# Gate and up blocks of a gated MLP with high and low activations side by side in one matmul, a bank per output block, in the order gate, up, down

### Which function is being tuned?

```python
def conv_ffn(h, w_up, conv_w, conv_b, w_down):     # h (1, 256, 2048), w_up (2048, 2 * 5632)
    u = h @ w_up
    u = lax.conv_general_dilated(                  # causal depthwise convolution, width 3
        u, conv_w[:, None, :], window_strides=(1,), padding=[(CONV_WIDTH - 1, 0)],
        dimension_numbers=('NWC', 'WIO', 'NWC'), feature_group_count=2 * D_FF) + conv_b
    gate, up = jnp.split(u, 2, axis=-1)
    return (jax.nn.silu(gate) * up) @ w_down       # w_down (5632, 2048)
...
        h = h + conv_ffn(rmsnorm(h, norm_ffn[i]), ffn_w_up[i], ffn_conv_w[i], ffn_conv_b[i], ffn_w_down[i])
```

### Which lines change?

The high and the low activations lie next to each other in one tensor `xx`. In the gate and up blocks the two matmuls with the high weights become one of 512 columns; the matmul with the low weights keeps 256 columns and adds to the first half of the same bank. Each of the four output blocks takes a bank of its own, so a gate block fills PA and PB and an up block PC and PD. ScalarE copies the second halves of the banks to `u_sb`, VectorE adds the first halves and then scales by `rstd`. A step now runs gate, up, down of the step before; the down block writes to PA and PB. The sum of squares for the norm is multiplied ahead of the fourth unit of the first gate block, and was behind that block. The order of the weight loads follows. The other stages keep their matmuls.

```diff
-        xhi = sb("xhi", [P, CH, SEQ], F32R)
-        xlo = sb("xlo", [P, CH, SEQ], F32R)
+        xx = sb("xx", [P, CH, 2, SEQ], F32R)
+        xhi, xlo = xx[:, :, 0], xx[:, :, 1]
...
+        GATE_BANKS = [p[:, 512 * i:512 * i + 512] for p in (PA, PB) for i in range(2)]
+        UP_BANKS = [p[:, 512 * i:512 * i + 512] for p in (PC, PD) for i in range(2)]
...
+        def wide_unit(pe, b4, j, banks, kq, added=None, count=None):
+            s = j % SLOTS
+            pe.wait_ge(lo_ready, b4 * 4 + j + 1)
+            for m in range(4):
+                if m == 2 and added is not None:
+                    pe.wait_ge(added, count)
+                for k in range(4):
+                    w, c = slice(m * P, (m + 1) * P), 4 * kq + k
+                    pe.matmul(banks[m], whi[:, s, k, w], xx[:, c].rearrange("p a t -> p (a t)"),
+                              start=c == 0, stop=False, skip_group_check=True)
+                    ins = pe.matmul(banks[m][:, 0:SEQ], wlo[:, s, k, w], xhi[:, c], start=False,
+                                    stop=c == CH - 1, skip_group_check=True)
             return ins
...
-                with pe.Fori(1, FF_STEPS - 1) as i:
-                    b4 = i * 3 + (B_FF[l] - 1)
-                    gate(i, b4, 0)
-                    down(i - 1, b4, 4, ohi, olo)
-                    up(i, b4, 8)
...
+                def step(i, b4, after_down):
+                    if after_down:
+                        pe.wait_ge(s["h_added"], i * 4 - 5)
+                        wide_unit(pe, b4, 0, GATE_BANKS, 0, s["h_added"], i * 4 - 4).then_inc(units_used, 1)
+                    else:
+                        pe.wait_ge(s["summed"], 1)
+                        wide_unit(pe, b4, 0, GATE_BANKS, 0).then_inc(units_used, 1)
+                    in_block(b4, 0, GATE_BANKS, 1)
+                    pe.wait_ge(s["summed"], i * 2)
+                    in_block(b4, 4, UP_BANKS)
+                    pe.wait_ge(s["summed"], i * 2 + 1)
+                    down(i - 1, b4, 8, ohi, olo, pair[0:2])
...
+                for kq in range(KQ):
+                    pe.wait_ge(x_lo, 4 * X_FFN[l] + kq + 1)
+                    if kq == KQ - 1:
+                        ssq_matmul(pe, R_FFN[l])
+                    wide_unit(pe, B_FF[l], kq, GATE_BANKS, kq).then_inc(units_used, 1)
...
+                def low_part(n, done, p):
+                    if not isinstance(n, int) or n > 0:
+                        act.wait_ge(s["third_tap"], n)
+                    act.wait_ge(units_used, done)
+                    for i in range(2):
+                        src = p[i][:].rearrange("p (m a t) -> p m a t", m=2, a=2)[:, :, 1]
+                        ins = act.activation(u_sb[:, 2 * i:2 * i + 2], src, ACT.Copy)
+                    ins.then_inc(s["low_part"], 1)
...
-                    dve.wait_ge(units_used, done)
-                    scaled_by_rstd(dve, u_sb, src[:], 1).then_inc(s["u_ready"], 1)
+                    dve.wait_ge(s["low_part"], n + 1)
+                    for i in range(2):
+                        high = p[i][:].rearrange("p (m a t) -> p m a t", m=2, a=2)[:, :, 0]
+                        part = u_sb[:, 2 * i:2 * i + 2]
+                        ins = dve.tensor_tensor(part, high, part, ALU.add)
+                    ins.then_inc(s["summed"], 1)
+                    dve.wait_ge(s["summed"], n + 1)
+                    dve.tensor_tensor(u_sb, u_sb, rstd[:, 1:2].broadcast_to([P, 4, SEQ]), ALU.mult)\
+                       .then_inc(s["u_ready"], 1)
...
                         if t == 0:
-                            evac_u(i * 2 - 1, 1, i * 4 + (FF_CH - 4), b4 * 4, PB)
+                            if after_down:
+                                add_block(s, b4, -1, PB[:], 3)
+                            else:
+                                evac_u(1, 1, FF_CH, pair[2:4])
...
                         if t == 4:
-                            evac_u(i * 2, 0, i * 4, b4 * 4 + 4, PA)
-                        if 5 <= t < 9:
-                            add_block(s, b4, t - 1, pair[2 + (t - 5) % 2][:], t - 5)
+                            evac_u(i * 2, 0, i * 4, pair[0:2])
...
+                        if t == 8:
+                            evac_u(i * 2 + 1, 1, i * 4 + FF_CH, pair[2:4])
+                        if t >= 9:
+                            add_block(s, b4, t - 1, pair[(t - 9) % 2][:], t - 9)
```

More of the change, by code:

```diff
@@ L197, in trunk @@
                                  "pT_evac pv o_hi o_lo h_added") for l in range(DEPTH)]
-        ffn = [Sems(f"ffn{l}", "u_ready taps first_tap second_tap third_tap "
+        ffn = [Sems(f"ffn{l}", "low_part summed u_ready taps first_tap second_tap third_tap "
                                "silu gated g_hi g_lo h_added") for l in range(DEPTH)]
@@ L322, in proj_unit @@
             return ins
+        def wide_unit(pe, b4, j, banks, kq, added=None, count=None):
[10 more added lines that the diff above has]
+                                    stop=c == CH - 1, skip_group_check=True)
+            return ins
         def proj_part(pe, b4, j, dst, ahi, alo, k):
@@ L428, in cross_and_ffn @@
                 column_block(B_FF[l] + 1, wu, FF_STEPS)
-                with sp.Fori(1, FF_STEPS - 1) as i:
+                with sp.Fori(1, FF_STEPS) as i:
                     gcol = sp.snap(i * 512)
@@ L435, in cross_and_ffn @@
                         load(b4, kq, wu[:, 4 * kq:4 * kq + 4, bass.ds(gcol, 512)])
+                    for kq in range(KQ):
+                        load(b4, 4 + kq, wu[:, 4 * kq:4 * kq + 4, bass.ds(ucol, 512)])
                     for nb in range(4):
[L437 to L446, removed]
+                        load(b4, 8 + nb, wd[:, bass.ds(drow, 4), 512 * nb:512 * nb + 512])
+                for nb in range(4):
+                    load(B_FF[l] + 3 * FF_STEPS - 1, nb, wd[:, FF_CH - 4:FF_CH, 512 * nb:512 * nb + 512])
             cross_and_ffn(0)
@@ L782, in mlp @@
                 s = ffn[l]
[L784 to L805, removed]
+                def in_block(b4, j0, banks, kq0=0):
+                    for kq in range(kq0, KQ):
+                        wide_unit(pe, b4, j0 + kq, banks, kq).then_inc(units_used, 1)
@@ L806, in down @@
+                def down(i, b4, j0, ghi, glo, banks):
                     pe.wait_ge(s["g_lo"], i + 1)
                     for nb in range(4):
-                        if nb >= 2 or after_down:
+                        if nb >= 2:
                             pe.wait_ge(s["h_added"], i * 4 + nb - 1)
-                        proj_unit(pe, b4, j0 + nb, pair[2 + nb % 2], ghi, glo, 0, True, True)\
+                        proj_unit(pe, b4, j0 + nb, banks[nb % 2], ghi, glo, 0, True, True)\
                             .then_inc(units_used, 1)
-                gate(0, B_FF[l], 0, wait_x=True)
@@ L814, in mlp @@
-                ssq_matmul(pe, R_FFN[l])
-                up(0, B_FF[l] + 1, 0)
-                with pe.Fori(1, FF_STEPS - 1) as i:
-                    b4 = i * 3 + (B_FF[l] - 1)
-                    gate(i, b4, 0)
-                    down(i - 1, b4, 4, ohi, olo)
-                    up(i, b4, 8)
[L823 to L827, removed]
+                def step(i, b4, after_down):
[10 more added lines that the diff above has]
+                    down(i - 1, b4, 8, ohi, olo, pair[0:2])
@@ new lines, in mlp @@
+                pe.wait_ge(crs[l]["h_added"], 2)
+                for kq in range(KQ):
+                    pe.wait_ge(x_lo, 4 * X_FFN[l] + kq + 1)
+                    if kq == KQ - 1:
+                        ssq_matmul(pe, R_FFN[l])
+                    wide_unit(pe, B_FF[l], kq, GATE_BANKS, kq).then_inc(units_used, 1)
+                pe.wait_ge(crs[l]["h_added"], 4)
+                pe.wait_ge(var_ready, R_FFN[l] + 1)
+                in_block(B_FF[l] + 1, 0, UP_BANKS)
+                step(1, B_FF[l] + 2, False)
@@ L829, in _ @@
+                with pe.Fori(2, FF_STEPS - 1) as i:
+                    step(i, i * 3 + (B_FF[l] - 1), True)
+                step(FF_STEPS - 1, B_FF[l] + 3 * FF_STEPS - 4, True)
+                pe.wait_ge(s["summed"], 2 * FF_STEPS)
+                down(FF_STEPS - 1, B_FF[l] + 3 * FF_STEPS - 1, 0, xhi[:, CH - 4:CH], xlo[:, CH - 4:CH], pair[2:4])
             cross(0)
@@ L1180, in g_hi, with step @@
                     act.activation(dst, yu_sb, ACT.Copy).then_inc(s["g_hi"], 1)
-                for t in range(4):
+                def step(i, b4, after_down, last=False):
+                    for t in range(12):
+                        if t == 0 and not after_down:
+                            low_part(1, b4 * 4, pair[2:4])
+                        if t == 4:
+                            low_part(i * 2, b4 * 4 + 4, pair[0:2])
+                        if t == 8:
+                            low_part(i * 2 + 1, b4 * 4 + 8, pair[2:4])
+                        if t == 2:
+                            g_hi(i - 1, ohi[:])
+                        if t == 10 and last:
+                            g_hi(i, xhi[:, CH - 4:CH])
```

(52 more changed lines are left out.)

### What did one profiled run look like?

How to read it: one execution, slowest core, us unless ns; L and a number is a source line. 1 busy time by engine, 2 the same in 40 slices (tenths; PEclk the granted TensorE clock), 3 DMA queues, 4 the chain that set the end, 5 groups by cost and what they waited for, 6 DMA issues and landing times.

```text
span 2468.7 us, 45014 instructions
## 1 busy us (share of the span) xinstructions
PE 2425.4 (98%) x19390; PEld 2362.2 (96%) x19390; DVE 1638.5 (66%) x1808; ACT 1140.8 (46%) x1274; POOL 8.6 (0%) x19
## 2 busy tenths in 40 slices
PE   6999999999999999999999999999999999999998
PEld 6898889999999999999999989889999999999998
DVE  5766677766666656665756866887656666666655
ACT  5545445644434434444535444556444444434444
POOL 1000000000000000000000000000000000000000
PEclk9999999999999999999999999999999999999999
DMA  7653433455555555555564454445555555555552
GB/s 262 200 170 119 136 103 139 169 188 187 181 178 185 186 177 181 187 170 189 170 205 154 158 174 163 154 137 172 182 192 177 180 187 176 183 185 187 178 180 69
DMA packets 211819, 423.93 MB, mean 172 GB/s; under 512 B 6896, under 2 KB 7184, under 8 KB 211216
## 3 DMA queue, kind: packets, MB, share of 16 engines
q1 hardware_dynamic: 211152, 421.69, 50.8%
q0 software_dynamic: 576, 0.92, 0.3%
HBM read 420.48 MB, written 2.10 MB: 171 GB/s over the span
## 4 chain that ended last, share of the span: by engine, by line
PE 96%; DVE 2%; ACT 1%; DMA 1%; issue 0%; SPq 0%; DVEq 0%; ACTq 0%
PE pair L307 31%; PE pair L309 30%; PE pair L308 30%; PE pair L609 1%; DVE wlo L221 1%; PE pair L600 0%; PE pair L620 0%; PE pair L599 0%; DMA raw<-in_x_w_kv 0%; ACT whi L213 0%; DMA raw<-in_mem 0%; PE pair L621 0%; PE pair L622 0%; PE pair L524 0%; PE pair L862 0%
## 5 line engine op out<-in xcount | busy, mean ns | idle before, releaser
L221 DVE TENSOR_TENSOR wlo<-raw,whi 128x2048 fp32r<-128x2048 f32 x396 | 905.7, 2290 | 488.7 <-ACT whi L213 488.5
L213 ACT ACTIVATE whi<-raw 128x2048 fp32r<-128x2048 f32 x396 | 756.4, 1912 | 974.3 <-PE pair L309 967.1
L307 PE MATMUL pair<-xhi,whi 128*128 128x256 f32 x4128 | 1175.9, 285 | 10.3 <-DVE wlo L221 9.0
L309 PE MATMUL pair<-xhi,wlo 128*128 128x256 f32 x4128 | 1169.1, 283 | 0.0
L308 PE MATMUL pair<-xlo,whi 128*128 128x256 f32 x4128 | 1169.1, 283 | 0.0
L307 PEld LDWEIGHTS pair<-xhi,whi 128*128 128x128 f32 x4128 | 793.3, 192 | 20.7 <-issue 19.0
L308 PEld LDWEIGHTS pair<-xlo,whi 128*128 128x128 f32 x4128 | 793.4, 192 | 1.2 <-issue 1.0
L309 PEld LDWEIGHTS pair<-xhi,wlo 128*128 128x128 f32 x4128 | 793.2, 192 | 0.0
L307 PE MATMUL pair<-ohi,whi 128*128 128x256 f32 x1792 | 510.0, 285 | 1.0 <-DVE olo L1476 1.0
L309 PE MATMUL pair<-ohi,wlo 128*128 128x256 f32 x1792 | 507.1, 283 | 0.0
L308 PE MATMUL pair<-olo,whi 128*128 128x256 f32 x1792 | 507.1, 283 | 0.0
(11 more groups left out here) (184 smaller groups left out, 1186.5 us busy)
## 6 DMA issues: line engine op xcount, KB each, us to landing
raw<-in_ffn_w_up SPq DMA_DIRECT2D x176, 1024.0 KB, 5.0
raw<-in_ffn_w_down SPq DMA_DIRECT2D x88, 1024.0 KB, 5.0
raw<-in_diff_w_qkv SPq DMA_DIRECT2D x48, 1024.0 KB, 5.1
raw<-in_swa_w_qkv SPq DMA_DIRECT2D x20, 1024.0 KB, 5.1
raw<-in_x_w_kv SPq DMA_DIRECT2D x16, 1024.0 KB, 6.3
raw<-in_swa_w_o SPq DMA_DIRECT2D x16, 1024.0 KB, 5.0
raw<-in_diff_w_o SPq DMA_DIRECT2D x16, 1024.0 KB, 5.1
raw<-in_x_w_q SPq DMA_DIRECT2D x8, 1024.0 KB, 5.5
```

Source lines behind the costliest of these rows:

```text
L213: act.activation(whi[:, s], raw[:, s], ACT.Copy).then_inc(hi_ready, 1)
L221: dve.tensor_tensor(wlo[:, s], raw[:, s], whi[:, s].bitcast(F32), ALU.subtract)\
L307: pe.matmul(dst, ahi, bhi, start=start, stop=False, skip_group_check=True)
L309: return pe.matmul(dst, alo, bhi, start=False, stop=stop, skip_group_check=True)
```

### How fast was the old version?

| | |
|---|---|
| time, median of 3 runs | 2471.1 us (2470.93 to 2472.24) |
| span of the profiled execution | 2468.7 us |
| TensorE busy | 2425.4 us, 98% of the span, 19390 matmuls |
| VectorE busy | 1638.5 us, 66% |
| ScalarE busy | 1140.8 us, 46% |
| granted TensorE clock | 0.996 of full speed |
| longest idle stretch of TensorE, after the first weights | 9.0 us |

### What was predicted before the run?

TensorE, busy 98% of the span with 96% of the chain, was taken to set the time; 2471.1 - 37 (fewer matmuls) + 1 gave about 2435 us, range 2427 to 2443 us.

### Faster or slower?

Faster: a run takes 0.92% less time than it did.

| | before | after |
|---|---|---|
| time, median of 4 runs each | 2471.67 us | 2449.6 us (2447.86 to 2449.8) |
| ratio | | 0.9908, 95% interval 0.9894 to 0.9922 |
| span of the profiled execution | 2468.7 us | 2447.8 us |
| TensorE busy, matmuls | 2425.4 us, 19390 | 2407.1 us, 16574 |
| VectorE busy | 1638.5 us | 1694.4 us |

What follows compares the result with a forecast made beforehand.

Steps and rivals of the forecast that it cites:

- the 0.347 us that were forecast: Gate and up blocks: one 512-column and one 256-column matmul take 0.227 + 0.120 us, against 0.360 us for three matmuls.
- 36 were forecast: Gate and up blocks, whole kernel: 2816 groups save 0.013 us each, about 37 us, with 1 us added back.
- the added reads and adds would cost no time: ScalarE copies, VectorE adds and scaling: one or two microseconds more per each of 44 blocks, while waiting for TensorE anyway.
- The rival that forecast a slower kernel: Down-to-gate hand-over: TensorE waits 3 us in each of 20 steps, losing 60 us, ending at 2494 us; chance of slower 0.04.
- The microsecond set aside for the earlier sum of squares: First gate block of each layer: the earlier sum of squares may cost a microsecond or two per layer.

### Why was the prediction half right?

**The main cause of the outcome.** The change takes one matmul in three from the gate and up blocks, and TensorE, which held 96% of the chain before and after, gets shorter by the fixed part of the matmuls that go. With the wide matmul taken apart again into two, and all the rest of the change kept, the kernel took 2471.66 us against 2471.83 us of before: the wide matmul alone makes the gain. But the pair of one 512-column and one 256-column matmul takes 0.3534 us in most of the MLP, against 0.360 us for the three matmuls of before, and not the 0.347 us that were forecast. So 1200 of the 1408 pairs of a layer save 0.0066 us each and not 0.013, and the kernel gained 22 us where 36 were forecast.

**The step that failed.** The prediction took the distances between matmul starts in two steady streams, 0.227 us with 512 columns and 0.120 us with 256, and added them: "a group of three cost 3 x 0.120 = 0.360 us and should now cost 0.227 + 0.120 = 0.347 us". Both distances are right: with all matmuls of these blocks widened to 512 columns they lay 0.2268 us apart, and with three of 256 columns 0.120. The sum is not right for a stream that alternates. A gate and an up block together hold 128 pairs. They take 45.23 us in alternation, and 44.54 us when the same matmuls run in runs of sixteen of each length, 44.60 us in runs of two; the steady sum is 44.39 us. With these orders the kernel took 2437.62 and 2438.56 us, inside the range of 2427 to 2443 us that was given. The alternating order thus costs about 12 us of the expected gain.

**What it is not.** It makes no difference to which half of the PSUM bank the product of the low weights is added (2449.65 us for the other half, 2449.6 us after the change). Nor does it matter whether the chunk of activations changes where the length changes: with the other order of chunks, runs of two took 2438.71 us and 2438.56, and runs of four 2445.68 and 2445.78. It is not a fixed price for a change between lengths either: runs of two, with twice as many changes as runs of four, lost 0.21 us in the two blocks against the steady sum, and runs of four 0.52. The granted clock is 1.00 in faster and slower stretches alike.

**Where the time goes.** The starts in the traces show both lengths off their steady distances. In alternation the next start follows a 512-column matmul after 0.2367 us on average (0.0099 more than in the steady stream) and a 256-column one after 0.1167 (0.0033 less). In runs of four these are 0.2323 and 0.1186 us, in runs of two 0.2332 and 0.1153. So runs of two lose no less on the wide matmuls than runs of four, but get more of it back on the narrow ones.

**What it hangs on, and what stays open.** The same alternation shows two speeds. In the kernel after the change, the 207 alternating pairs behind the matmul that adds up the sum of squares for the norm, in the first layer's MLP, take 0.3467 us each, up to the next down block; behind that block of 256-column matmuls the alternation takes 0.3534 us and stays there. The second layer does the same, and so do the two other alternating kernels (the product of the low weights into the other half of the bank, or ahead of the wide matmul). In the slower stretches every third pair takes 0.36 us and the others 0.35; the faster ones hold no pair of 0.36 us. In these kernels, then, the speed of an alternating stretch goes with what ran just before it, and it lasts to the end of the stretch. Runs of two, four and sixteen show no such thing: behind the sum-of-squares matmul a pair takes at most 0.0006 us less than in the later steps. That the faster stretch meets the forecast of 0.347 us is in part luck, since its two terms are off there too, by like amounts each way (0.2316 and 0.1151 us). Whether the sum-of-squares matmul brings the faster speed by its form, or by the hold of about 0.2 us behind it, was not tried. Why the distances move as they do with the order is not explained.

**The other terms.** That the added reads and adds would cost no time was right: ScalarE and VectorE were busy 43 and 56 us longer, and with the wide matmul taken apart again, and those operations kept, the kernel took its old time. The rival that forecast a slower kernel, a wait of 3 us at each hand-over from a down block to the next gate block, did not occur: the idle time before these matmuls is 0.0 us, and the down block goes over into the gate block at the usual 0.12 us. It counted 20 such hand-overs; the trace has nine in each layer, 18, so its 60 us would have been 54. The microsecond set aside for the earlier sum of squares was not needed: the start behind that matmul is held by about 0.2 us in each layer, and was before the change too (0.19 us before, 0.18 after). Not foreseen was that the 208 pairs behind it in each layer would run at 0.3467 us.

### What carries over to other kernels?

Joining two matmuls with the same weights saves the fixed part of one, here 0.0133 us at best; on an engine that is 98% busy, that is worth reading from two steady streams of different length. But do not add steady distances for a stream that mixes lengths: measure the mixed stream, and try the same matmuls in other orders, since here that alone was worth another 11 to 12 us. A part of the change that only moves work to idle engines can be checked for cost by undoing the other part alone.

### What did the runs show of the hardware?

In steady streams at a granted clock of 1.00 (2.4 GHz), each matmul with its own weight load took 0.120 us for 256 columns and 0.2268 us for 512, so 0.0133 and 0.0135 us above columns / 2.4 GHz. The Trainium skill, page "TensorE: Matmul & The Clock Gate", section "Wait — 56ns, not 53.3ns?", gives about 2.5 ns above that for matmuls back to back. This trace, in which a weight load stands ahead of each matmul, does not agree: 13 ns, and the measurement decides here.

A stream of the two lengths is not the sum of both, and its speed depends on order and, in alternation, on what ran before: it ran at 0.3534 us a pair behind a run of 256-column matmuls, and at 0.3467 us behind the sum-of-squares matmul. In runs of sixteen the first five distances of a 512-column run behind a 256-column run were 0.228 to 0.236 us, the later ones 0.225 to 0.228.

The weight loads give no reason that the trace shows: in the slower stretch a load starts within 0.01 us of the start of the matmul ahead (926.06 us the matmul, 926.07 the load), and in the faster one too (482.14 and 482.15 us). The Trainium skill says on the same page, in the section "Architectural detail: the array is 16× 32×32, not 1× 128×128", that the engine's queue can pull weight loads ahead of matmuls in flight. Whether the two speeds come from a lead gained or lost there, no run here shows.
